# Dilated attention inside a fused two-layer network: value products with the values stationary and two heads on two column halves, then a transpose per step

### What is the reference?

```
s = einsum('brnqhe,brnkhe->brnhqk', qs, kb) * E**-0.5 + bias
s = where(mask, s, -inf)
lse = logsumexp(s, axis=-1)
p = exp(s - lse[..., None])
o = einsum('brnhqk,brnkhe->brnqhe', p, vb)
...
w = softmax(stack(lses, 0), axis=0)
return einsum('pbsh,pbshe->bshe', w, stack(outs, 0))
```

### What does the change do?

`values` now has the values stationary (128 x 64 per head) and the turned probabilities moving (128 columns), with the two heads writing partitions 0 to 63 and 64 to 127 of the result. The result, which stands turned, is moved to SBUF by ScalarE (`move_oT`), transposed by TensorE (`turn_back`, one transpose a step, one step later, into the bank that `total` uses) and moved to `stage` by VectorE. `total` goes ahead of `values`, `move_out` goes ahead of `weigh` on VectorE, and the stores go one step later.

```diff
@@ -1883,8 +1883,9 @@
         LOADS = 2 + 6 + 12
         STORES = (1, 4, 1)
         loaded = [sem("loaded0"), sem("loaded1")]
-        names = ("consts", "scored", "biased", "p_done", "p_turned", "p_moved", "o_made", "o_moved")
-        consts, scored, biased, p_done, p_turned, p_moved, o_made, o_moved = (sem(n) for n in names)
+        oT = sb("oT", [P, 2, P])
+        names = ("consts", "scored", "biased", "p_done", "p_turned", "p_moved", "o_made", "oT_moved", "o_turned", "o_moved")
+        consts, scored, biased, p_done, p_turned, p_moved, o_made, oT_moved, o_turned, o_moved = (sem(n) for n in names)
         stored = [sem(f"stored{n}") for n in range(3)]
         w_ada = sb("w_ada", [P, 2, KB, ADA_W])
         acc, ones, row = sb("acc", [P, 2, 2, ADA_W]), sb("ones", [P, 1]), sb("row", [1, 2, ADA_W])
@@ -1909,6 +1910,10 @@
             return range(3 * g, min(3 * g + 3, len(PRODUCTS)))
 
         unit_due = {due(u): u for u in range(ADA_UNITS)}
+
+        def rows_begun(g):
+
+            return sum(1 for n in unit_due if n <= g)
 
         def table_of(d, t):
             if d == 0:
@@ -2016,9 +2021,9 @@
                     load_ada(unit_due[g + 1] + 2)
                 if g - 2 in unit_due:
                     store_ada(unit_due[g - 2])
-                if g > 2:
-                    late(g - 3)
-            for g in range(HEADS * ST - 3, HEADS * ST):
+                if g > 3:
+                    late(g - 4)
+            for g in range(HEADS * ST - 4, HEADS * ST):
                 late(g)
             bg.end(sp)
             sp.wait_ge(ada_stored, 16 * ADA_UNITS)
@@ -2070,18 +2075,26 @@
                 b, d, t = j % 2, s // TILES, s % TILES
                 pe.wait_ge(p_moved, g + 1)
 
-                wait(pe, o_moved, g)
+                wait(pe, oT_moved, g)
                 n = wide(d) // P
-                for h in range(2):
-                    for c in range(n):
-                        last = pe.matmul(ps_o[:, h * AE:(h + 1) * AE], pT[:, s % 2, h, c, :], v[:, b, v_block(d, t) + c, h * AE:(h + 1) * AE],
+                for c in range(n):
+                    for h in range(2):
+                        mine = slice(h * AE, (h + 1) * AE)
+                        last = pe.matmul(ps_o[mine, 0:P], v[:, b, v_block(d, t) + c, mine], pT[:, s % 2, h, c, :],
                                          start=(c == 0), stop=(c == n - 1))
                 last.then_inc(o_made, 1)
 
-            def total(u):
+            def turn_back(g):
+                pe.wait_ge(oT_moved, g + 1)
+                wait(pe, o_moved, g)
+                wait(pe, row_moved, rows_begun(g + 2))
+                pe.transpose(ps_a[:, 0:P], oT[:, g % 2, :], ident[:, :]).then_inc(o_turned, 1)
+
+            def total(u, turned_back):
                 n = rows_of(u)
                 pe.wait_ge(weighted, u + 1)
                 wait(pe, row_moved, u)
+                wait(pe, o_moved, turned_back)
                 pe.matmul(ps_a[0:1, 0:n * ADA_W], ones[:, :], acc[:, u % 2, 0:n, :], start=True, stop=True).then_inc(summed, 1)
 
             for g in range(LEAD):
@@ -2093,12 +2106,16 @@
                 turn(g)
                 if g + 2 < HEADS * ST:
                     score(g + 2)
+                if g in unit_due:
+                    total(unit_due[g], g - 2)
                 if g:
                     values(g - 1)
-                if g in unit_due:
-                    total(unit_due[g])
+                if g > 1:
+                    turn_back(g - 2)
                 bg.multiply(pe, LEAD + g)
             values(HEADS * ST - 1)
+            turn_back(HEADS * ST - 2)
+            turn_back(HEADS * ST - 1)
 
         @block.vector
         def _(dve):
@@ -2131,8 +2148,8 @@
                     last.then_inc(weighted, 1)
 
             def move_out(g):
-                dve.wait_ge(o_made, g + 1)
-                dve.tensor_copy(stage[:, g % ST, 0:P], ps_o[:, 0:P]).then_inc(o_moved, 1)
+                dve.wait_ge(o_turned, g + 1)
+                dve.tensor_copy(stage[:, g % ST, 0:P], ps_a[:, 0:P]).then_inc(o_moved, 1)
 
             dve.wait_ge(consts, 1)
             for g in range(LEAD):
@@ -2141,16 +2158,16 @@
                 if g % ST == 0:
                     dve.wait_ge(loaded[g // ST % 2], 16 * LOADS * (g // ST // 2 + 1))
                 bias(g)
+                if g > 2:
+                    move_out(g - 3)
                 for n in products_in(g):
                     if PRODUCTS[n][2] == 0:
                         dve.drain()
                     weigh(*PRODUCTS[n])
-                if g > 1:
-                    move_out(g - 2)
                 bg.join(dve, LEAD + g)
             bg.join(dve, LEAD + HEADS * ST)
-            move_out(HEADS * ST - 2)
-            move_out(HEADS * ST - 1)
+            for g in range(HEADS * ST - 3, HEADS * ST):
+                move_out(g)
 
         @block.scalar
         def _(act):
@@ -2170,6 +2187,11 @@
                 wait(act, o_made, g - 1)
                 act.activation(pT[:, s % 2, :, 0:n, :], ps_t[:, :].rearrange("p (h c q) -> p h c q", h=2, q=P)[:, :, 0:n, :], ACT.Copy).then_inc(p_moved, 1)
 
+            def move_oT(g):
+                act.wait_ge(o_made, g + 1)
+                wait(act, o_turned, g - 1)
+                act.activation(oT[:, g % 2, :], ps_o[:, 0:P], ACT.Copy).then_inc(oT_moved, 1)
+
             def move_row(u):
                 n = rows_of(u)
                 act.wait_ge(summed, u + 1)
@@ -2182,10 +2204,14 @@
                 exps(g)
                 if g:
                     move(g - 1)
-                if g - 1 in unit_due:
-                    move_row(unit_due[g - 1])
+                if g > 1:
+                    move_oT(g - 2)
+                if g in unit_due:
+                    move_row(unit_due[g])
                 bg.move(act, LEAD + g)
             move(HEADS * ST - 1)
+            move_oT(HEADS * ST - 2)
+            move_oT(HEADS * ST - 1)
             bg.move(act, LEAD + HEADS * ST)
 
 
```

### Where does the old version spend its time?

The page is one execution under the profiler, slowest core; times in us unless marked ns, Lnnn a source line. Parts: engine busy times, 40 slices in busy tenths (PEclk is TensorE's granted clock), DMA queues, the critical chain, the costliest instruction groups (busy, mean ns, idle before and its releaser), DMA issues. The chain is left out here.

```text
span 4003.8 us, 48185 instructions
## 1 busy us (share of the span) xinstructions
PE 3512.2 (88%) x16881; PEld 2311.3 (58%) x16881; DVE 1895.7 (47%) x4073; ACT 1088.2 (27%) x2218; POOL 1253.6 (31%) x1004
## 2 busy tenths in 40 slices
PE   8999997998898999999995898998867776949996
PEld 3745776676445667667565447574457764524442
DVE  2046662553663566766873450425479485240011
ACT  1023333442332232433442440221114112111111
POOL 2211010433333555655663452002212553211110
PEclk9999998999998999999998996998988877969998
DMA  4255532322541121112114423123325713347986
GB/s 133 92 165 143 163 120 79 107 84 101 203 148 32 58 65 56 46 55 65 52 43 156 163 111 84 42 71 104 115 78 157 255 51 125 119 173 253 325 313 230
DMA packets 417236, 494.07 MB, mean 123 GB/s; under 512 B 70786, under 2 KB 320922, under 8 KB 417011
## 3 DMA queue, kind: packets, MB, share of 16 engines
q1 hardware_dynamic: 391559, 463.71, 34.9%
q0 software_dynamic: 4608, 16.78, 1.6%
q10 hardware_dynamic: 20844, 10.68, 0.9%
HBM read 362.32 MB, written 128.77 MB: 123 GB/s over the span
## 5 line engine op out<-in xcount | busy, mean ns | idle before, releaser
L1067 POOL TENSOR_TENSOR hgrn_queries<-hgrn_qd,hgrn_pair_decay 128x640 f32<-128x640 f32 x192 | 263.2, 1390 | 293.3 <-PE hgrn_ps_a L1182 253.5
L1117 PE MATMUL hgrn_ps_w<-xT,hgrn_ring 128*128 128x512 f32 x432 | 196.0, 600 | 1.8 <-PEq L34 1.8
L396 PE MATMUL gla_bg_ps<-gla_bg_w,xT 128*128 128x256 f32 x768 | 186.0, 386 | 5.8 <-DMA gla_bg_w<-in_w_in_ab_dram 5.8
L530 POOL TENSOR_TENSOR l_wsum<-l_ring 128x512 f32<-128x512 f32 x14 | 20.0, 1430 | 507.9 <-PE att_bg_ps L562 187.2
L1721 PE MATMUL end_ps_z<-end_w,end_yT 128*128 128x512 f32 x384 | 166.9, 594 | 1.4 <-ACT end_yT L1668 1.4
L2843 PE MATMUL end_ps_z<-end_w,end_yT 128*128 128x512 f32 x384 | 167.3, 595 | 0.8 <-ACT end_yT L2771 0.8
L396 PEld LDWEIGHTS gla_bg_ps<-gla_bg_w,xT 128*128 128x128 f32 x768 | 144.4, 193 | 36.5 <-issue 10.6
L1287 DVE TENSOR_TENSOR hgrn_k_end<-hgrn_kd,hgrn_end_decay 128x128 f32<-128x128 f32 x168 | 136.0, 848 | 9.0 <-issue 2.2
L1117 PEld LDWEIGHTS hgrn_ps_w<-xT,hgrn_ring 128*128 128x128 f32 x432 | 81.6, 193 | 94.1 <-issue 93.8
L1117 PE MATMUL hgrn_ps_w<-hgrn_xs,hgrn_wsum 128*128 128x512 f32 x288 | 130.5, 601 | 4.6 <-ACT hgrn_sig L1401 4.6
L2162 ACT ACTIVATE att_s_sb<-att_s_sb,att_shift 128x256 f32<-128x256 f32 (+1 forms) x192 | 88.9, 464 | 166.3 <-DVE att_shift L2119 166.2
(11 more groups left out here) (681 smaller groups left out, 7861.5 us busy)
## 6 DMA issues: line engine op xcount, KB each, us to landing
expw_wg<-in_exp_w_gate_dram SPq DMA_DIRECT2D x16, 2048.0 KB, 10.1
expw_wu<-in_exp_w_up_dram SPq DMA_DIRECT2D x16, 2048.0 KB, 16.3
expw_wd<-in_exp_w_down_dram SPq DMA_DIRECT2D x16, 2048.0 KB, 21.9
att_w_ada<-in_ada_w_dram SPq DMA_DIRECT2D x24, 1024.0 KB, 6.8
hgrn_ring<-in_w_in_c_dram SPq DMA_DIRECT2D x18, 1024.0 KB, 5.4
l_ring<-in_w_in_ab_dram SPq DMA_DIRECT2D x14, 1024.0 KB, 5.7
end_gt<-gate_l SPq DMA_DIRECT2D x16, 768.0 KB, 8.6
hgrn_ring<-in_w_in_c_dram SPq DMA_DIRECT2D x24, 512.0 KB, 5.6
```

The lines of the kernel that those rows point to most:

```text
L396: last = pe.matmul(bank[0:job.rows, q * job.width:(q + 1) * job.width], job.acts[:, k, t * P:t * P + job.rows], w[:, k, 0:job.width], star ...
L1067: pool.tensor_tensor(queries[:, d, s, :].rearrange("p (b a c) -> p b a c", b=POINTS, a=PC), q, f, ALU.mult).then_inc(queries_done, 1)
L1117: last = pe.matmul(bank[:, :], a[:, k, :], x(k), start=(fresh and k == 0), stop=(k == HK - 1), skip_group_check=True)
```

### How long did it take before?

| what | value |
|---|---|
| time, median of 3 runs | 4005.32 us (4003.27 to 4006.92) |
| span of the profiled execution | 4003.8 us |
| TensorE busy over the span | 3512.2 us (88%) |
| VectorE busy over the span | 1895.7 us (47%) |
| ScalarE busy over the span | 1088.2 us (27%) |
| steps of the attention stage | 96, from 247.1 to about 653.9 us for their value products |
| value matmuls | 640 instructions, 91.5 us busy (a float32 matmul is two instructions) |

### Did it help?

New time over old: 1.0135, so slower.

| kernel | time, median | ratio to before, 95% interval |
|---|---|---|
| before | 4006.12 us (4 runs, 4003.27 to 4020.58) | |
| changed | 4068.57 us (4 runs, 4062.5 to 4072.18) | 1.0135 (1.0111 to 1.0159) |

The two medians alone give 1.0156, inside the interval.

The account below looks back on a forecast made before the run. The prediction took TensorE to bound the attention stage before; with weighing in the loop, 422 us of steps plus 30 less 10 gave about 442 against 406, 36 us more: 4041 us, range 4008 to 4078.

Parts of the forecast that it names:

- TensorE bounds the stage before and waits there for VectorE's shift: Attention stage before the change: TensorE busy 389 of 415 us, waiting 24 us in 27 waits for VectorE's shift.
- TensorE's own work falls by about 16 us: TensorE, 96 attention steps: overlapping column halves save some 35 us on values, the transpose back adds 19 us.
- the weighing enters a loop from score to score: VectorE, attention steps: 1.44 us of weighing joins the loop; a dilation 1 step takes 4.4 us against 3.88.
- TensorE's other work, 2.3 us a step: TensorE, dilation 1 step: only about 2.3 us of background and turning is there to fill 3.1 us.
- the plain steps: Attention steps, score to score: 4.4, 4.9 and 3.9 us for dilations 1, 4 and 16, 32 each, 422 us.
- Totals and joins: Attention stage: the totals, now inside the loop, and the joins add about 30 us.
- the steps after the last weighing: End of the attention stage: the last ten steps, without weighing, give back 10 us.
- The strongest way to the other side: Attention stage: background fills the loop, VectorE's order costs nothing, 16 us come off, 3989 us; chance of faster 0.12.

### Why was the prediction right, and where it fell short?

**The main cause.** The changed kernel was predicted slower, at 4041 us (4008 to 4078), and took 4068.57 us against 4006.12. The cause is one swap on VectorE: the move of the result out of PSUM now stands ahead of the weighing of the modulation, and so VectorE waits for TensorE's transpose first and weighs afterwards, while TensorE waits for VectorE's next shift (the scaled row maximum that follows the bias). With the swap alone undone, and all the rest of the change kept, the kernel took 3986.06 us; with the swap alone made, in the kernel before, it took 4066.91 us.

**That TensorE bounds the stage before and waits there for VectorE's shift: right.** Those waits were 24.1 us before and 83.5 us after. The rise of 59.4 us compares with the 56.6 us by which the stage grew, from 408.2 to 464.8 us between its first score and its last.

**That TensorE's own work falls by about 16 us: right in size as a sum, its parts were off.** The value products were to fall from 0.88 to about 0.45 us a step in dilations 1 and 4; they take 0.59 us to the next start, as the queue of weight loads stands idle for 0.17 us before the transpose. In dilation 16 they went from 0.44 to 0.37 us, not to half. The transpose takes about 0.17 us instead of 0.2. In return less time goes by in the background products behind it, TensorE's unrelated projection (in dilation 16, 14 of them took 1.62 us up to the turning of the probabilities, now 1.56). With the swap undone the stage was 18.1 us shorter than before the change (390.1 against 408.2 us).

**That the weighing enters a loop from score to score: right in mechanism.** For one step of dilation 1 the sum was 4.4 us against 3.88 before; the same step took 4.36 us after and 3.64 us with the swap undone. It also said that TensorE's other work, 2.3 us a step, can't fill the 3.1 us of transpose's tail, copy, weighing, bias and shift: TensorE waited for the shift 80 times in 96 steps, 27 times before.

**The mis-sized term: the plain steps.** The prediction set 4.4, 4.9 and 3.9 us from score to score for dilations 1, 4 and 16, from one early step. The score starts of the timeline, up to the 86th, give 51 plain steps, in which neither a total (TensorE's sum of a modulation unit) nor a join (VectorE's addition for the background product) falls, the first step left out; their means are 4.70, 5.19 and 4.40 us. So the prediction was 0.3, 0.29 and 0.5 us too low, over 32 steps each 35 us. Totals and joins, 30 us predicted, came to about 22 us by the same count; the steps after the last weighing gave back about 7 us, 10 predicted; and the first step is short (1.96 us) and 96 scores have 95 distances between them, about 7 us less. So the stage took 464.8 us where the prediction's sum had 442, and grew by 56.6 us and not by 36: 20.6 of the 27.6 us by which the forecast missed. Most of the rest is that the profiled execution of the changed kernel, 4062.5 us, was the shortest of its four.

One early step hid two things. First, the later units of the modulation need a drain (VectorE finishes what it has under way) ahead of each product, so that three products take 1.60 us and not 1.44, and start 0.39 us after the copy's start, where every second early step has 0.21. A late step of dilation 1 shows both (timeline of the changed kernel):

```profile
619.08 0.29 DVE L2152 COPY att_stage<-att_ps_a 128x128 f32<-128x128 f32 x1 [1.64 <-PE att_ps_a L2091]
619.47 1.60 DVE L2146 SCALAR_TENSOR_TENSOR att_acc<-att_w_ada,sT,att_acc 128x256 f32<-128x256 f32 x3
...
620.99 0.42 DVE L2132 CUSTOM_DVE_ANT_0 att_s_sb<-att_ps_s,att_tab 128x256 f32<-128x256 f32 x1
```

Here the bias comes 1.91 us after the copy's start, 1.70 us in the early step that took 4.36 us, and the step takes 4.57 us. In undisturbed early steps the distance is in turn 1.56 and 1.74 us: over some 40 late steps that makes about 10 us, an estimate.

Second, a weighing product took much longer while GpSimd was adding up operands of the background product. The longest step of the stage, 7.53 us, is one of the plain ones:

```profile
486.83 0.70 PE L2059 MATMUL att_ps_s<-att_k,att_q 64*128 64x256 f32 x4 [0.97 <-DVE att_shift L2136]
...
488.42 0.29 DVE L2152 COPY att_stage<-att_ps_a 128x128 f32<-128x128 f32 x1 [1.64 <-PE att_ps_a L2091]
...
488.75 1.27 POOL L530 TENSOR_TENSOR l_wsum<-l_ring 128x512 f32<-128x512 f32 x1 [71.25 <-PE att_bg_ps L562]
488.80 4.34 DVE L2146 SCALAR_TENSOR_TENSOR att_acc<-att_w_ada,sT,att_acc 128x256 f32<-128x256 f32 x3
...
493.06 0.41 DVE L2132 CUSTOM_DVE_ANT_0 att_s_sb<-att_ps_s,att_tab 128x256 f32<-128x256 f32 x1
...
494.36 0.70 PE L2059 MATMUL att_ps_s<-att_k,att_q 64*128 64x256 f32 x4 [3.98 <-DVE att_shift L2136]
```

Three products took 4.34 us, and all of it stood in the loop. In the changed kernel's stage the 14 products of this form that overlap GpSimd's work took 1.01 us in the mean, and none of the 210 others took more than 0.49 us: about 7 us more. The prediction had no term for it; in the kernel before, 15 such products took 1.39 us in the mean, but stood outside the loop. No run takes GpSimd's work away, so this rests on the timing alone. The rest of the 35 us wasn't separated.

**The strongest way to the other side, that the background fills the loop and the time falls to 3989 us, didn't come.** Its time is close to that of the kernel with VectorE's order put back, 3986 us: TensorE's gain was real, and the order on another engine hid it.

### What carries over to other kernels?

On an engine that works in order, independent work that fits into a wait belongs ahead of that wait, not behind it, when another engine waits for what follows; here some 1.5 us of it in each of 86 steps cost about 60 us (4006 to 4067 us with the swap alone). Before moving a block, draw the ring of waits from one instruction to its next turn and add up what stands in it; a ring longer than the busiest engine's own step is the new bound. Then size it from steps of each kind, early and late, not from one, and with the slow cases of the block that was moved: a block that didn't matter outside the ring brings them in with it.

### What did the runs show of the hardware?

- Products on two column halves run two at a time: eight instructions of 128 moving columns took 0.59 us to the next start, idle time of 0.17 us included, so 0.42 us / 8 = 0.053 us each. Array-wide instructions took about 0.11 us each, with 128 moving columns (16 background products in 1.79 us) as with 64 (the eight value products before, 0.88 us). The Trainium skill, TensorEngine Tiling (Array Packing), Key Properties, says that tiles operate independently and can load weights and multiply in parallel; the trace fits that, with two instructions under way from the start on, but doesn't show on which half each lies. With the two heads one after the other in the program the time was the same, 3988 against 3986 us.
- A change between halves and the full array costs time: weight loads stand idle for 0.17 us ahead of that of the transpose (its row ends in "[0.17 <-issue]"), where the background's loads followed the array-wide values of the kernel before at once. The same section of the Trainium skill says that changing the tiling mode drains TensorE. The trace agrees, with 0.17 us here.
- Scores of the same shape and count took 0.70 us in steps of dilation 1 and 1.28 us in dilation 4 (at 351.35 and 291.08 us of the kernel before), whose queries and keys are read at a stride of four elements. The Trainium skill, SBUF — State Buffer, Door 1: The DMA port swizzle, notes that SBUF is read in lines of 16 bytes and that each access that crosses to a new line pays a penalty; at a stride of four float32 every element lies on a new line. The numbers fit, but no run here isolates it.
- The granted clock fell after idle time of TensorE. The longest wait of the changed kernel, 4.0 us ahead of a score, in the view of stretches (TensorE's busy us and instructions behind the length, the clock in the third column from the end):

```profile
490.00:492.00 2.00, 0.38 (x4) 0.14 (x2) 1.85 (x3) 0.00 (x0) 1.68 (x3) 1.00 0.91 293
492.00:494.00 2.00, 0.00 (x0) 0.00 (x0) 1.92 (x6) 0.00 (x0) 1.84 (x2) 1.00 1.09 364
494.00:496.00 2.00, 1.64 (x13) 0.98 (x14) 0.30 (x1) 1.58 (x6) 0.28 (x1) 0.80 1.07 335
496.00:498.00 2.00, 2.00 (x10) 2.00 (x11) 1.36 (x4) 0.27 (x1) 0.00 (x0) 0.50 1.19 286
...
500.00:502.00 2.00, 2.00 (x19) 1.11 (x16) 0.24 (x1) 1.09 (x4) 0.00 (x0) 1.00 1.01 396
```

  TensorE stood still, and in the stretch from 496 to 498 us, with TensorE busy again, the clock was at 0.50, the lower of its two levels (1.2 GHz of 2.4); from 500 us on it was back. Over the stage its mean was 0.97 against 0.99 before, and 0.99 again with VectorE's order put back. The lower clock comes and goes with the waits: 0.96 in the kernel before with the swap alone. Its part of the 57 us wasn't separated; it is at most some 10 us, an estimate from these means: 0.03 of 472 us is 14 us, 0.01 of the 415 us before is 4 us.
